# The final norm moved beside the sixteenth expert of a transformer step

## The edit

The separate `final_norm` block is gone. Its loads, squares, roots, scalings and stores stand in the block of the experts, in the last step. Tiles are loaded from `s_acc` once the fifteenth expert's scatters have landed (latent parts first), into 18 buffers that lie over weight tiles and gathered rows no longer needed, and are normed and stored as they are. The sixteenth expert isn't added to `s_acc`: its 288 rows are gathered from `s_acc`, its result is added in SBUF, and these rows are normed again and scattered over the outputs after all 18 stores have landed.

```diff
--- before.py
+++ after.py
@@ -143,6 +143,7 @@
             "silu_cols": sb("silu_cols", [P, 2, DK]),
             "AFF": sb("aff", [P, NT, NE]),
             "IDX": sb("slot_row", [P, NE, 3], U32),
+            "out_row": [sb(f"last_out_row{i}", [P, 1], U32) for i in range(2)],
             "sems": [],
         }
         with ExitStack() as mid:
@@ -172,7 +173,6 @@
             pers["expert_weights"] = ExpertWeights(nc, a, ex)
             routing(nc, a, pers)
             experts(nc, a, pers)
-        final_norm(nc, a, pers)
 
 
 def clear_semaphores(nc, sems):
@@ -1967,6 +1967,7 @@
         v, pre_ready, pre_done = sem("r_dve"), sem("r_prefix_ready"), sem("r_prefix_done")
         hot_done, ids_done, ids_read, id_chain = sem("r_one_hot"), sem("r_ids"), sem("r_ids_read"), sem("r_ids_chain")
         setup = sem("r_setup")
+        in_sample, sample_done = sb("part_in_sample", [P, 2]), sem("r_sample_rows")
         AFF, IDX, W = t["AFF"], t["IDX"], t["expert_weights"]
         groups = ((0, 0, CT), (1, CT, NT))
         runs = ((0, 0, CT), (1, CT, CT + LT // 2), (1, CT + LT // 2, NT))
@@ -2102,7 +2103,13 @@
             with dve.Fori(1, NE // 2) as j:
                 pair(j)
             index(NE - 1, 1)
+            nc.vector.tensor_scalar(in_sample[:], ids[1][:, 0:2, 1], -float(CTX), None, ALU.add).then_inc(sample_done, 1)
+            dve.wait_ge(sample_done, 1)
+            for i in two:
+                nc.vector.scalar_tensor_tensor(t["out_row"][i][:], ids[1][:, i:i + 1, 0], float(P),
+                                               in_sample[:, i:i + 1], ALU.mult, ALU.add).then_inc(sample_done, 1)
             dve.wait_ge(id_chain, PRIMED + NE)
+            dve.wait_ge(sample_done, 3)
 
         @block.tensor
         def _(pe):
@@ -2158,6 +2165,10 @@
         self.a = a
         self.raw = [sb(f"w_piece{r}", F32) for r in range(self.RING)]
         names = ("w_e_gate", "w_e_up", "w_e_down")
+
+        with ExitStack() as below:
+            self.under = {(n, f, part): below.enter_context(nc.sbuf_tensor(f"z_in_{n}_{part}{f}", [P, D], F32))
+                          for part in ("hi", "lo") for n in names for f in range(self.NF)}
         self.hi = {n: [sb(f"{n}_hi{f}", F32R) for f in range(self.NF)] for n in names}
         self.lo = {n: [sb(f"{n}_lo{f}", F32R) for f in range(self.NF)] for n in names}
         self.loaded = [sem(f"w_piece_loaded{r}") for r in range(self.RING)]
@@ -2223,6 +2234,29 @@
         rows_zeroed, ylo_copied, y_summed = sem("e_rows_zeroed"), sem("e_y_lo"), sem("e_y_summed")
         mods, gs2, IDX, ident = (t[k] for k in ("mods", "gs2", "IDX", "ident"))
         SH = 3 * DK
+
+        out_row = t["out_row"]
+        ss, ms, rs = sb("z_ss", [P, NT + 3]), sb("z_ms", [P, NT + 3]), sb("z_rs", [P, NT + 3])
+        LAST = NE - 1
+        ORDER = tuple(range(CT, CT + 6)) + tuple(range(CT)) + tuple(range(CT + 6, NT))
+        gate_up = lambda f: [W.under[n, f, part][:] for n in ("w_e_up", "w_e_gate") for part in ("hi", "lo")]
+        raw = lambda r: W.raw[r][:].rearrange("p k c -> p (k c)")
+        fg = raw(0)
+        z = ([raw(1)] + [rows[0][:, i, 0:D] for i in range(3)] + [raw(2)] + gate_up(0)[0:2] + [raw(3)] + gate_up(1)
+             + [raw(4)] + gate_up(2) + [raw(5)])
+        assert len(z) == NT
+        dumps = gate_up(0)[2:]
+        SQUARES = ((0, 2), (2, 5), (5, 8), (8, 11))
+        NORMS = ((0, 0), (0, 3), (3, 6), (6, 9))
+        BATCHES = ((0, 2), (2, 3), (3, 5), (5, 6), (6, 8), (8, 9), (9, 11), (11, 12), (12, 14), (14, 16), (16, 18),
+                   (18, 19), (19, 20), (20, 21))
+        batch_of = lambda m: [lo <= m < hi for lo, hi in BATCHES].index(True)
+        late_added, ctx_added, rows_fetched = sem("e_late_added"), sem("e_ctx_added"), [sem(f"e_fetched{i}") for i in range(3)]
+        g_loaded, z_loaded = sem("z_g_loaded"), [sem(f"z_loaded{m}") for m in range(NT)]
+        ss_done, ms_done, rs_done, z_done = sem("z_ss"), sem("z_ms"), sem("z_rs"), sem("z_y")
+        lat_stored, ctx_stored, fix_added, fix_done = sem("z_lat_stored"), sem("z_ctx_stored"), sem("z_fix_added"), sem("z_fix_y")
+        fix_stored = sem("z_fix_stored")
+        yp, ysm = a["y_prompt"][0], a["y_sample"][0]
         block = x.enter_context(nc.Block())
 
         def wait_pos(eng, sem, value):
@@ -2263,6 +2297,53 @@
                     W.load(sp_dma, ring, name, f, e + 1 if ahead else e)
 
             pairs(sync, load)
+
+            def load_z(m):
+
+                n = ORDER[m]
+                sp_dma(z[m], a["s_acc"][n * P:(n + 1) * P, :]).then_inc(z_loaded[m], 16)
+
+            def store_z(m):
+                n = ORDER[m]
+                sp.wait_ge(z_done, m + 1)
+                dst, stored = (yp[n * P:(n + 1) * P, :], ctx_stored) if n < CT else \
+                    (ysm[(n - CT) * P:(n - CT + 1) * P, :], lat_stored)
+                sp_dma(dst, z[m]).then_inc(stored, 16)
+
+            sp.wait_ge(wlo_done, PIECES * LAST + W.HEAD)
+            sp_dma(fg, a["final_g"].partition_broadcast(P)).then_inc(g_loaded, 16)
+            sp.wait_ge(xT_done, DK * LAST)
+            sp.wait_ge(aff_done, LAST)
+            sp.wait_ge(late_added, 32)
+            for m in range(4):
+                load_z(m)
+            sp.wait_ge(wlo_done, PIECES * LAST + W.HEAD + 1)
+            load_z(4)
+            sp.wait_ge(gu_done, NF * LAST + 1)
+            load_z(5)
+            sp.wait_ge(ctx_added, 16)
+            load_z(6)
+            sp.wait_ge(wlo_done, PIECES * LAST + W.HEAD + 2)
+            load_z(7)
+            store_z(0)
+            sp.wait_ge(gu_done, NF * LAST + 2)
+            for m in range(8, 12):
+                load_z(m)
+            store_z(1)
+            store_z(2)
+            sp.wait_ge(wlo_done, PIECES * LAST + W.HEAD + 3)
+            load_z(12)
+            store_z(3)
+            sp.wait_ge(gu_done, NF * LAST + 3)
+            for m in range(13, 17):
+                load_z(m)
+                store_z(m - 9)
+            sp.wait_ge(wlo_done, PIECES * LAST + W.HEAD + 4)
+            load_z(17)
+            for m in range(8, NT):
+                store_z(m)
+            sp.wait_ge(lat_stored, 16 * LT)
+            sp.wait_ge(ctx_stored, 16 * CT)
 
         @block.gpsimd
         def _(pool):
@@ -2293,13 +2374,58 @@
             gather(0, 0, 0)
             gather(1, 1, 0)
             scatter(0, 0, 0)
-            with pool.Fori(1, NE // 2) as j:
+            with pool.Fori(1, NE // 2 - 1) as j:
                 gather(2 * j, 0, j)
                 scatter(2 * j - 1, 1, j)
                 gather(2 * j + 1, 1, j)
                 scatter(2 * j, 0, j)
-            scatter(NE - 1, 1, 0)
-            pool.wait_ge(added, 48 * NE)
+            gather(LAST - 1, 0, NE // 2 - 1)
+            scatter(LAST - 2, 1, NE // 2 - 1)
+            gather(LAST, 1, NE // 2 - 1)
+            pool.wait_ge(added, 48 * (LAST - 1))
+            for i, (_, n, kind) in enumerate(parts):
+                pool.wait_ge(ys_done, 6 * (LAST - 1) + 2 * (i + 1))
+                nc.gpsimd.indirect_dma_start(
+                    out=a["s_acc"], out_offset=bass.IndirectOffsetOnAxis(ap=idx[0][i][0:n, :], axis=0),
+                    in_=ys[i][0:n, :], in_offset=None, compute_op=ALU.add).then_inc(late_added if kind else ctx_added, 16)
+
+            def fetch(i):
+
+                n = parts[i][1]
+                nc.gpsimd.indirect_dma_start(
+                    out=rows[1][0:n, i, 0:D], out_offset=None, in_=a["s_acc"],
+                    in_offset=bass.IndirectOffsetOnAxis(ap=idx[1][i][0:n, :], axis=0)).then_inc(rows_fetched[i], 16)
+
+            def root(b):
+
+                lo, hi = BATCHES[b]
+                pool.wait_ge(ss_done, hi)
+                n = parts[lo - NT][1] if lo >= NT else P
+                nc.gpsimd.tensor_scalar(ms[0:n, lo:hi], ss[0:n, lo:hi], 1.0 / D, EPS, ALU.mult, ALU.add)\
+                    .then_inc(ms_done, 1)
+                pool.wait_ge(ms_done, b + 1)
+                power = t["neg_half"][0:n] if hi - lo == 1 else t["neg_half"][:].to_broadcast([P, 2])
+                nc.gpsimd.tensor_tensor(rs[0:n, lo:hi], ms[0:n, lo:hi], power, ALU.pow).then_inc(rs_done, 1)
+
+            pool.wait_ge(xT_done, DK * NE)
+            pool.wait_ge(late_added, 32)
+            fetch(0)
+            fetch(1)
+            pool.wait_ge(ctx_added, 16)
+            for b in range(3):
+                root(b)
+            fetch(2)
+            for b in range(3, len(BATCHES)):
+                root(b)
+            pool.wait_ge(lat_stored, 16 * LT)
+            pool.wait_ge(ctx_stored, 16 * CT)
+            for i, (_, n, kind) in enumerate(parts):
+                pool.wait_ge(fix_done, i + 1)
+                nc.gpsimd.indirect_dma_start(
+                    out=ysm if kind else yp,
+                    out_offset=bass.IndirectOffsetOnAxis(ap=(out_row[i][:] if kind else idx[1][i][0:n, :]), axis=0),
+                    in_=ys[i][0:n, :], in_offset=None).then_inc(fix_stored, 16)
```

(86 more changed lines are left out.)

## The computation

```python
def rmsnorm(x, g):
    xf = x.astype(jnp.float32)
    out = xf * lax.rsqrt(jnp.mean(xf * xf, axis=-1, keepdims=True) + EPS)
    return (out * g.astype(jnp.float32)).astype(x.dtype)

def expert_choice(h, w_router, w_e_gate, w_e_up, w_e_down):
    ...
    g, idx = lax.top_k(aff.transpose(0, 2, 1), cap)
    b_idx = jnp.arange(B)[:, None, None]
    xs = h[b_idx, idx]
    hid = jax.nn.silu(jnp.einsum('becd,edf->becf', xs, w_e_gate)) * jnp.einsum('becd,edf->becf', xs, w_e_up)
    ys = jnp.einsum('becf,efd->becd', hid, w_e_down) * g[..., None].astype(h.dtype)
    return jnp.zeros_like(h).at[b_idx, idx].add(ys)
    ...
x = x + gate2 * expert_choice(h2, w_router, w_e_gate, w_e_up, w_e_down)
...
y_prompt = rmsnorm(xp, final_g)
y_sample = rmsnorm(xs, final_g)
```

## Where the time went without the edit

| what | us |
| --- | --- |
| time, median of 3 (lowest, highest) | 2744.43 (2743.33, 2745.27) |
| profiled execution, its own time | 2744.07 |
| its span | 2742.2 |
| gate and up matmuls of the sixteenth expert end (last `silu_gate` starts) | 2660.3 |
| last matmul, end | about 2675 |
| last output piece of the sixteenth expert, start | 2676.7 |
| its last scatter, issue start | 2677.69 |
| first load of `final_norm`, start | 2689.87 |
| first square, start | 2695.27 |
| last scaling, start | 2737.36 |
| scatter from issue to landing, median from 2490 us on | 6.0 |
| load of a tile of `s_acc` from issue to landing, median | 7.2 |

### One profiled run, no edit

The page is one execution under the profiler, slowest core; times in us unless marked ns, Lnnn a source line. Parts: engine busy times, 40 slices in busy tenths (PEclk is TensorE's granted clock), DMA queues, the critical chain, the costliest instruction groups (busy, mean ns, idle before and its releaser), DMA issues. The chain is left out here.

```text
span 2742.2 us, 45501 instructions
## 1 busy us (share of the span) xinstructions
PE 2476.2 (90%) x13398; PEld 2068.5 (75%) x13399; DVE 1845.0 (67%) x3288; ACT 1504.4 (55%) x2736; POOL 1285.3 (47%) x1193
## 2 busy tenths in 40 slices
PE   8999788999999999999999799962699999999990
PEld 4999675777877777778777588852498998989880
DVE  3444464888888878888888434448666767667653
ACT  3444324778888877888877522220154555545433
POOL 1333203887798778878988433331012221222214
PEclk9999898999999999999999899975599999999995
DMA  7222221000000000000000333340277878778747
GB/s 232 67 73 72 78 61 32 22 22 22 24 22 22 22 25 22 22 22 22 25 22 16 105 126 124 127 145 0 78 206 185 229 174 213 200 195 215 178 101 293
DMA packets 261716, 263.47 MB, mean 96 GB/s; under 512 B 23424, under 2 KB 223088, under 8 KB 261296
## 3 DMA queue, kind: packets, MB, share of 16 engines
q1 hardware_dynamic: 240992, 211.79, 25.5%
q0 software_dynamic: 10752, 38.05, 6.6%
q10 hardware_dynamic: 9808, 11.68, 1.2%
HBM read 200.86 MB, written 60.78 MB: 95 GB/s over the span
## 5 line engine op out<-in xcount | busy, mean ns | idle before, releaser
L129 POOL TENSOR_TENSOR probT_lo<-probT,probT_hi 128x512 fp32r<-128x512 f32 x640 | 816.0, 1289 | 178.1 <-ACT probT_hi L1526 141.1
L1312 DVE TENSOR_REDUCE chunk_max<-A_ps 128x1 f32<-128x512 f32 x640 | 436.6, 684 | 155.1 <-PE A_ps L1304 141.9
L1523 ACT ACTIVATE probT<-S_ps 128x512 f32<-128x512 f32 x640 | 381.4, 596 | 177.7 <-PE S_ps L1423 148.2
L1580 DVE TENSOR_TENSOR sum_ps<-sum_ps,probT 128x512 f32<-128x512 f32 x608 | 417.5, 687 | 10.6 <-ACT probT L1523 9.9
L1526 ACT CAST probT_hi<-probT 128x512 fp32r<-128x512 f32 x640 | 397.5, 621 | 20.4
L2285 POOL DMA_INDIRECT s_acc<-ys,idx x48 | 79.9, 1665 | 464.9 <-DVE ys L2418 400.7
L1304 PE MATMUL A_ps<-k_hi,q_hi 96*128 96x512 f32 x640 | 262.7, 412 | 21.6 <-DVE chunk_max L1312 20.7
L1466 PE MATMUL O_ps<-probT_hi,v_hi_lo 128*128 128x512 f32 x640 | 268.1, 419 | 1.7 <-ACT probT_hi L1526 1.7
L1468 PE MATMUL O_ps<-probT_lo,v_hi_lo 128*128 128x512 f32 x640 | 259.0, 405 | 6.4 <-POOL probT_lo L129 6.4
L1421 PE MATMUL S_ps<-q_hi,k_hi 97*128 97x512 f32 x640 | 261.3, 408 | 3.3 <-issue 2.1
L1422 PE MATMUL S_ps<-q_lo,k_hi 96*128 96x512 f32 x640 | 256.6, 401 | 0.0
(11 more groups left out here) (417 smaller groups left out, 5870.2 us busy)
## 6 DMA issues: line engine op xcount, KB each, us to landing
w_piece<-in_w_e_gate SPq DMA_DIRECT2D x64, 512.0 KB, 6.4
w_piece<-in_w_e_up SPq DMA_DIRECT2D x64, 512.0 KB, 7.2
w_piece<-in_w_e_down SPq DMA_DIRECT2D x64, 512.0 KB, 7.1
kpeT<-in_w_mod SPq DMA_DIRECT2D x32, 512.0 KB, 3.8
s_rows<-row SPq DMA_DIRECT2D x18, 520.0 KB, 3.0
s_acc<-kpeT SPq DMA_DIRECT2D x18, 512.0 KB, 2.6
z<-s_acc SPq DMA_DIRECT2D x18, 512.0 KB, 7.2
x_tile<-in_x_sample SPq DMA_DIRECT2D x16, 512.0 KB, 3.5
```

The source lines that it names most:

```text
L129: return eng.tensor_tensor(lo, src, hi.bitcast(F32), ALU.subtract)
L1312: nc.vector.reduce_max(mx[:, i, c:c + 1], A_ps[s % 2][:], AX.X).then_inc(max_done, 1)
L1523: nc.scalar.activation(prob[s % RING][:], S_ps[s % 2][:], ACT.Exp, scale=SCALE).then_inc(exp_done, 1)
L1580: ins = nc.vector.tensor_tensor(sum_ps[:], sum_ps[:], prob[s % RING][:], ALU.add)
```

## Expected

VectorE's work behind the last hidden activation (2669) was taken to run to 2691; the last square, root and scaling (4 us) and three scatters led to about 2705 in the profile, 2707 us timed, range 2696 to 2721.

## On the chip

The edit saved 1.3% of the run time.

| | before | after |
| --- | --- | --- |
| time, median of 4 (lowest, highest), us | 2743.88 (2741.05, 2745.27) | 2709.15 (2702.62, 2711.58) |
| ratio after / before | 1 | 0.9871, 95% interval 0.9852 to 0.9890 |
| profiled execution, its own time (span), us | 2744.07 (2742.2) | 2702.62 (2700.8) |
| last copy of the fifteenth expert's context rows starts, us | 2634.66 | 2627.82 |
| from there to the end of the span (the tail), us | 107.5 | 73.0 |

A forecast was written before the change was run, and what follows sets the result against it.

The forecast's parts named there:

- The loads start under the sixteenth expert, and the traffic takes about 52 us: Loads, squares, scalings and most stores go under the sixteenth expert: about 19 MB at 366 GB/s, from 2638 to about 2690.
- Eleven squares ahead of the last hidden block delay it by 8 us: On ScalarE, eleven squares of 1.24 us precede the last hidden activation, done near 2669 in place of 2661.
- VectorE has 21 us of work behind it: After the last hidden activation VectorE still has nine scalings, six output pieces and three additions: 21 us, to 2691.
- The last three scatters land 6 us after issue: At the kernel's end, three scatters are issued in 1.3 to 1.6 us each and land 6 us later.
- The span ends when the last scatter has landed: The profile ends with the three scatters' landing, about 2705 against 2742.2, so 37 us saved.
- TensorE waits and its clock may fall, at up to 14 us: Ahead of the down projection TensorE waits several us; if its clock falls then, up to 14 us are added.

## Review

### Why the prediction was right

Forecast were 2707 us (2696 to 2721) and a saving of 37 us; measured were 2709.15 us and 34.7 us. The main cause is the overlap: with the same merged code but every load held back until the sixteenth expert was written, the kernel took 2743.62 us against 2746.07 us of the kernel before beside it (ratio 0.9992, interval 0.9981 to 1.0003), so the rest of the change taken together is worth nothing that this interval tells from zero. That the total came within 2.3 us of the forecast is partly luck: the work up to the landing of the last scatter took 5.9 us less than forecast, and 8.6 us that the forecast didn't have stood behind it. The steps, in us after the start of ScalarE's last copy for the fifteenth expert (2634.7 in the trace of before, 2627.8 in that of after; from there to the end of the span is called the tail):

| step | forecast | measured |
| --- | --- | --- |
| first square starts | 8.8 | 6.5 |
| last hidden block has left ScalarE (before: 26.9) | 34.3 | 32.0 |
| last of the stores has landed | 55.3 | 57.0 |
| VectorE is through with its additions | 56.3 | 53.9 |
| last corrected rows are scaled | 60.3 | 58.8 |
| last scatter has landed | 70.3 | 64.4 |
| end of the span | 70.3 | 73.0 |

- **The loads start under the sixteenth expert, and the traffic takes about 52 us.** Right: from the issue of the first load (2630.7) to the landing of the last store (2684.8) it was 54.1 us, and the DMA engines were full for some 45 us at 403 GB/s (2635 to 2680). The first square came 2.3 us sooner than forecast, mostly as 3.6 us passed from the issue of the first load to it and not the 5.4 us taken from the norm of before.
- **Eleven squares ahead of the last hidden block delay it by 8 us.** Right in kind, somewhat large: the last hidden product of VectorE started 5.1 us later in the tail than before (31.1 against 26.0). From the first square to the last hidden block ScalarE took 25.5 us, as forecast; the stretch only began 2.3 us sooner, and the block of before had left 0.6 us later than I had read.
- **VectorE has 21 us of work behind it.** It had 22 us (32.0 to 53.9), with little more than 1 us of waiting. (The forecast's own sum was 1 us off: 2669 and 21 us make 2690, not the 2691 it went on with.) But VectorE isn't alone: with each scaling cut to 32 of its 1024 columns the tail fell by 1.6 us only, though VectorE's last scaling came 2.9 us sooner, as the last store, for which the last scatters wait, landed at 56.8 us in place of 57.0; with nine of the 18 stores left out the tail fell by 1.7 us; with both, by 6.4 us. The forecast had the two chains, the traffic and VectorE, at 55.3 and 56.3 us and named only the second. As they lie so close its sum was good, yet either one alone as "the bound" would have been a wrong guide to the next change.
- **The last three scatters land 6 us after issue.** Mis-sized: 6 us was the median of all scatters with addition, most of them of 128 rows. The last scatter has 32 rows, and that of the kernel before took 3.5 us (2677.7 to 2681.2). The plain write of 32 rows that now comes last took 3.0 us, those of 128 rows 4.4 and 3.5 us; so most of the error is the number of rows, not the missing addition. Moreover the first scatter was issued 1.1 us before the last scaling had ended. From the last scaling to the last landing it was 5.6 us in place of 10. Leaving the three out altogether shortened the tail by 5.8 us.
- **The span ends when the last scatter has landed.** This is the step that failed. 8.6 us follow, 8.2 of them GpSimd's DRAIN at the end of the block, in which no engine computes and no DMA moves. The trace of before had the same price (7.9 us from 2681.3) between the experts and the norm; I took the whole gap between the last scatter and the norm for the landing of a scatter and a block boundary, gave the boundary no price, and counted all of it as saved. It was moved to the end instead. With the three last scatters left out it was still 7.9 us.
- **TensorE waits and its clock may fall, at up to 14 us.** It waited 5.0 us and the granted clock was 0.53 on the mean of 2658 to 2662 (nearly all of it at the 1.2 GHz level), 0.74 on the mean of the next 6 us and 1.00 (2.4 GHz) from 2668. From the last hidden product to the first and from the first to the second output piece it took 3.3 and 4.1 us, against 2.6 and 2.7 us before: about 2 us of the 14, and part of it hidden behind VectorE's scalings.

### What to carry to other kernels

Work that runs alone at full DMA rate is best put beside work that leaves the DMA queues idle, even where an eighth of it (288 of 2304 rows) must be done again: here the 65 us between the last expert's last output piece and the end (42.8 to 107.5 us of the tail) became 30 us (from the 42.8 us at which the expert ended when it ran without the norm to the 73.0 us of the tail after). Before counting the gap between two blocks as saved, look at what fills it: if it is an engine's own closing instruction, merging the blocks only moves it to the end. And where two chains are forecast within a few microseconds of each other, relieve both in an experiment before naming one as the bound.

### What the runs showed of the hardware

- GpSimd's DRAIN (the instruction with which it leaves a block) took 7.91 or 8.16 us in all seven profiles at the end of the block that issued indirect DMAs, with no DMA moving. It was 7.91 us also where the last indirect DMA was a gather some 40 us earlier. In blocks of the same kernels without indirect DMAs it took 0.60 to 8.5 us, but there GpSimd was still computing during it, and it ended at most 0.08 us after GpSimd's last instruction; here it began over 1 us after GpSimd's last instruction had ended, and nothing was left to compute. That the indirect DMAs are its cause is argued from this pattern; no run left them all out. The Trainium skill, "VectorE: DVE Perf Modes", section "The DRAIN you can't avoid", tells of drains of about 12 ns, constant, in a kernel's preamble and postamble, and of a pipeline flush after each VectorE operation. The measurement differs from both: this record is GpSimd's, at a block's end, and worth 0.3% of the kernel.
- GpSimd's `z_ms` on a column of one or two numbers takes 0.18 to 0.20 us in five of its 14 instances in the kernel after, and 0.48 to 2.98 us in the nine that start 0.4 us or more ahead of the end of a VectorE instruction that reads two operands from SBUF. Each of these nine ends 0.04 to 0.06 us after such an instruction ends: six after the first, two after the second and the longest after the third in a row. VectorE's scalings take 1.27 to 1.29 us all the while, against 1.28 to 1.31 us before. The Trainium skill, "SBUF — State Buffer", section "SBUF: two separate sides", has GpSimd and VectorE, where its instruction has two SBUF inputs, share a port pair as an exclusive lock, held for a whole instruction. The ends of the nine agree.
- Loads and stores in one queue reached 416 to 420 GB/s (2658 to 2676) at 512 KB each, but a load then took 11 to 13 us from issue to landing, against 7.2 us in the norm of before.
